# ScalarE's side work in an attention loop placed between the exponentials and the copy of each unit, and half of the mixed heads split two units sooner

## The edit

On ScalarE the weight rounding, the squares, the norm factor and the head splits of unit `w` stand after `att_exp(w + 1)` and before `att_copy(w)`, where they stood after `att_copy(w)`. The high parts of the four window-head tiles are made in unit 22 instead of 23, after a new semaphore (`x1_free`) tells that TensorE has read the old contents of `XH` for the last time; their low parts are all made by VectorE in unit 22 instead of 23 and 24, and the scaling takes two units instead of four. TensorE's `low_piece`s run in units 23 to 30 instead of 24 to 31; unit 31 has half of the first chunk of the high half of `w_out` (`high_chunk`), and the other half of it stands before the last product with the values. The last sum of squares stands after chunk 5 instead of chunk 4. Two roundings of weight panels come sooner: one in unit 27 instead of 28, one in unit 31 instead of behind the loop.

```diff
--- before.py
+++ after.py
@@ -427,6 +427,8 @@
                     mm.then_inc(once("fill1_half"), 1)
                 elif piece == 7:
                     mm.then_inc(panel_done, 1)
+                elif n in (44, 45):
+                    mm.then_inc(once("x1_free"), 1)
 
             def out_pass(o, p, t, c, c0, xh_first=False):
 
@@ -453,6 +455,17 @@
                 if half == 1:
                     mm.then_inc(panel_done if t % 4 == 3 else once("low_tile"), 1)
 
+            def high_chunk(c, tiles):
+
+                p = FIRST["out1"][0] + 2
+                if c == 4:
+                    pe.wait_ge(w_lo, p + 1)
+                    pe.wait_ge(once("att_logits"), 62 if tiles[0] == 0 else 64)
+                pe.wait_ge(once("mix_split"), c + 1)
+                for t in tiles:
+                    mm = out_pass(PG[:, t, :], p, t, c, 4)
+                return mm
+
             def swa_scores(w):
                 j, qb = divmod(w, NB)
                 if w >= 2:
@@ -543,9 +556,11 @@
                 if w < 23:
                     fill_piece(2 * w + 2)
                     fill_piece(2 * w + 3)
-                elif w >= 24:
-                    low_piece(2 * (w - 24))
-                    low_piece(2 * (w - 24) + 1)
+                elif w < 31:
+                    low_piece(2 * (w - 23))
+                    low_piece(2 * (w - 23) + 1)
+                else:
+                    high_chunk(4, (0, 1))
                 att_turn(w)
                 if w % NB == 0 and w >= NB:
                     swa_pv(w // NB - 1) if w <= 16 else diff_pv(w // NB - 5)
@@ -556,18 +571,12 @@
                     turn_values(t, 1)
                 if w >= 18 and w % NB == 2:
                     mix_sums((w - 18) // NB)
+            high_chunk(4, (2, 3))
             diff_pv(3)
-
-            p = FIRST["out1"][0] + 2
-            pe.wait_ge(w_lo, p + 1)
-            pe.wait_ge(once("att_logits"), 64)
-            for c in range(4, DC):
-                pe.wait_ge(once("mix_split"), c + 1)
-                for t in range(4):
-                    mm = out_pass(PG[:, t, :], p, t, c, 4)
-                if c == 4:
-                    mix_sums(4)
-            mm.then_inc(panel_done, 1)
+            high_chunk(5, range(4))
+            mix_sums(4)
+            high_chunk(6, range(4))
+            high_chunk(7, range(4)).then_inc(panel_done, 1)
             p = FIRST["out1"][0] + 3
             pe.wait_ge(w_lo, p + 1)
             acc, sq = once("n2_acc"), once("n2_sq")
@@ -891,8 +900,8 @@
                 for c in range(4) if k == 0 else [3 + k]:
                     act.activation(MSQ[:, c, :], MIX[:, c, :], ACT.Square).then_inc(once("mix_sq"), 1)
 
-            def mix_hi(k):
-                for c in range(4) if k == 0 else [3 + k]:
+            def mix_hi(k, tiles=None):
+                for c in tiles or [3 + k]:
                     act.wait_ge(once("mix_y"), c + 1)
                     act.activation(XH[:, c, :], MIX[:, c, :], ACT.Copy).then_inc(once("mix_hi"), 1)
 
@@ -901,25 +910,27 @@
             for w in range(32):
                 if w + 1 < 32:
                     att_exp(w + 1)
-                att_copy(w)
-                if w in (9, 10, 16, 17):
-                    copy_values({9: 1, 10: 2, 16: 3, 17: 4}[w], 1)
-                if w == 23:
-                    act.wait_ge(panel_done, FIRST["fill1"][0] + 6)
-                    mix_hi(0)
                 if w % NB == 3 and w <= 23:
                     hi_ahead(FIRST["fill1"][0] + w // NB)
+                if w == 22:
+                    for n in range(2):
+                        act.wait_ge(once("x1_free"), n + 1)
+                        mix_hi(0, (2 * n, 2 * n + 1))
+                if w == 27:
+                    hi_ahead(FIRST["out1"][0])
+                if w == 31:
+                    hi_ahead(FIRST["out1"][0] + 1)
                 if w >= 17 and w % NB == 1:
                     mix_square((w - 17) // NB)
                 if w >= 18 and w % NB == 3:
                     factor("mix", MR[:], 1, (w - 19) // NB + 1)
                 if w >= 25 and w % NB == 1:
                     mix_hi((w - 21) // NB)
-                if w == 28:
-                    hi_ahead(FIRST["out1"][0])
+                att_copy(w)
+                if w in (9, 10, 16, 17):
+                    copy_values({9: 1, 10: 2, 16: 3, 17: 4}[w], 1)
             mix_hi(3)
             mix_square(4)
-            hi_ahead(FIRST["out1"][0] + 1)
             factor("mix", MR[:], 1, 5)
             mix_hi(4)
             hi_ahead(FIRST["out1"][0] + 2)
@@ -1386,25 +1397,22 @@
             for w in range(32):
                 if w % 2 == 1 and w <= 23:
                     fill1_out(w // 4, 0 if w % 4 == 1 else 1)
-                if w == 24:
-                    mix_lo(0, (2, 3))
-                if w >= 25:
-                    low_out(w - 25)
+                if w >= 24:
+                    low_out(w - 24)
                 if w + 2 < 32:
                     att_logits(w + 2)
                 if w + 1 < 32:
                     att_probs(w + 1)
                 if w % NB == 1 and w >= 5:
                     swa_out(w // NB - 1) if w <= 17 else diff_out(w // NB - 5)
-                if 20 <= w < 24:
-                    mix_scale(0, [w - 20])
+                if w in (20, 21):
+                    mix_scale(0, (2 * w - 40, 2 * w - 39))
                 if w >= 24 and w % NB == 0:
                     mix_scale((w - 20) // NB)
-                if w == 23:
-                    mix_lo(0, (0, 1))
+                if w == 22:
+                    mix_lo(0, range(4))
                 if w >= 25 and w % NB == 1:
                     mix_lo((w - 21) // NB)
-            low_out(7)
             mix_scale(3)
             diff_out(3)
             mix_lo(3)
```

## What the kernel has to compute

```python
y_a = swa_sink_attention(q_a, k_a, v_a, sinks, slopes)        # 8 heads of 64, window 128
y_a = rms_norm(y_a, swa_out_g)                                 # over all 512 columns
# differential attention, causal, 4 heads, two maps each, values 128 wide
s = einsum("bqhmd,bkhmd->bhmqk", q_blk, k) * HEAD_DIM ** -0.5
s = where(dist >= 0, s - slopes * dist, -inf)
p = softmax(s, axis=-1)
out = einsum("bhqk,bkhe->bqhe", p[:, :, 0] - lam * p[:, :, 1], v)
y_b = rms_norm(out, subln_g) * (1.0 - lambda_init)             # over each head's 128
mix = concatenate([y_a, y_b], axis=-1)
x = x + rms_norm(mix @ w_out, attn_post_g)
h2 = rms_norm(x, ffn_pre_g)                                    # then the feed-forward part and the second layer
```

## The kernel as it stood

| | us |
|---|---|
| median of 3 executions | 1414.31 (1414.29 to 1415.37) |
| the profiled execution: its own time | 1412.3 |
| the profiled execution: its span | 1410.0 |
| TensorE busy in the span | 1330.9 (94%) |
| VectorE busy | 853.0 (60%) |
| ScalarE busy | 580.2 (41%) |
| GpSimd busy | 230.5 (16%) |
| mean granted TensorE clock | 0.977 of full speed |

### Its profile

One profiled execution on the slowest core, in us unless ns is written; L12 is line 12 of the kernel. 1 busy time (PEld: TensorE's weight loads), 2 busy tenths in 40 slices (PEclk: granted clock), 3 DMA queues, 4 the chain that ended last, 5 costly groups with the idle time before them and its releaser, 6 DMA issues.

```text
span 1410.0 us, 16190 instructions
## 1 busy us (share of the span) xinstructions
PE 1330.9 (94%) x6006; PEld 1037.7 (74%) x6006; DVE 853.0 (60%) x1471; ACT 580.2 (41%) x848; POOL 230.5 (16%) x181
## 2 busy tenths in 40 slices
PE   7999778899999999999999999899799989999996
PEld 6776556688888888888888767777568855657885
DVE  6455554688888378738853433569987256663242
ACT  5344645543443134323422334413555246654231
POOL 2222211000000000000000324320004511114451
PEclk9999989999999999999999999899999999999998
DMA  4211111023222222222222231412113210011411
GB/s 189 90 61 60 39 43 68 30 90 105 104 89 90 104 104 89 90 100 109 89 90 94 85 120 60 149 35 85 60 64 115 90 60 30 31 30 64 165 70 60
DMA packets 17785, 116.48 MB, mean 83 GB/s; under 512 B 1984, under 2 KB 2240, under 8 KB 4544
## 3 DMA queue, kind: packets, MB, share of 16 engines
q1 hardware_dynamic: 16320, 108.35, 21.6%
q10 hardware_dynamic: 1408, 7.37, 1.4%
HBM read 111.52 MB, written 4.19 MB: 82 GB/s over the span
## 4 chain that ended last, share of the span: by engine, by line
PE 79%; DVE 13%; ACT 4%; issue 2%; DMA 0%; ACTq 0%; DVEq 0%; SPq 0%
PE PG L337 20%; PE PG L338 20%; PE PG L339 20%; PE PX L424 5%; PE PX L690 3%; PE PG L719 2%; PE PX L599 1%; PE PX L729 1%; DVE MD L1576 1%; DVE XC L1602 1%; DVE WL L1197 1%; DVE MD L1594 1%; ACT WH L777 1%; PE PX L373 1%; DVE SM L1591 1%
## 5 line engine op out<-in xcount | busy, mean ns | idle before, releaser
L317 POOL TENSOR_TENSOR WL<-RAW,WH 128x512 fp32r<-128x512 f32 x168 | 227.2, 1385 | 1147.0 <-ACT WH L777 1147.0
L337 PE MATMUL PG<-XH,WH 128*128 128x512 f32 x992 | 392.6, 396 | 17.3 <-DVE WL L1197 9.3
L338 PE MATMUL PG<-XL,WH 128*128 128x512 f32 x992 | 387.8, 391 | 0.0
L339 PE MATMUL PG<-XH,WL 128*128 128x512 f32 x992 | 387.7, 391 | 0.0
L777 ACT ACTIVATE WH<-RAW 128x2048 fp32r<-128x2048 f32 x100 | 191.5, 1915 | 383.9 <-PE PG L339 374.9
L337 PEld LDWEIGHTS PG<-XH,WH 128*128 128x128 f32 x992 | 187.3, 189 | 64.6 <-DVE WL L1197 12.0
L338 PEld LDWEIGHTS PG<-XL,WH 128*128 128x128 f32 x992 | 187.4, 189 | 39.6 <-issue 1.4
L339 PEld LDWEIGHTS PG<-XH,WL 128*128 128x128 f32 x992 | 187.2, 189 | 39.5
L1197 DVE TENSOR_TENSOR WL<-RAW,WH 128x2048 fp32r<-128x2048 f32 x58 | 132.7, 2287 | 18.8 <-ACT WH L777 18.7
L337 PE MATMUL PG<-AH,WH 128*128 128x512 f32 x256 | 99.6, 389 | 0.0
L338 PE MATMUL PG<-AL,WH 128*128 128x512 f32 x256 | 99.6, 389 | 0.0
(11 more groups left out here) (292 smaller groups left out, 1963.9 us busy)
## 6 DMA issues: line engine op xcount, KB each, us to landing
RAW<-panels SPq DMA_DIRECT2D x100, 1024.0 KB, 4.7
x_spill<-XT ACTq DMA_DIRECT2D x1, 2048.0 KB, 6.3
XT<-x_spill ACTq DMA_DIRECT2D x1, 2048.0 KB, 7.7
outT<-SQ SPq DMA_DIRECT2D x4, 512.0 KB, 3.0
XT<-xT ACTq DMA_DIRECT2D x2, 512.0 KB, 6.4
XT<-xT SPq DMA_DIRECT2D x2, 512.0 KB, 9.1
RGW<-rgw ACTq DMA_DIRECT2D x1, 1024.0 KB, 4.8
UK<-uk ACTq DMA_DIRECT2D x1, 512.0 KB, 5.7
```

Of the source, the lines that this page charges most:

```text
L317: ins = pool.tensor_tensor(WL[:, s].rearrange("p a b -> p (a b)")[:, piece], RAW[:, s, piece], WH[:, s].rearrange("p a b -> p (a b)")[:, p ...
L337: pe.matmul(o, WH[:, s, c, ms], xh[:, c, :], start=(c == 0), stop=False)
L338: pe.matmul(o, WH[:, s, c, ms], xl[:, c, :], start=False, stop=False)
L339: mm = pe.matmul(o, WL[:, s, c, ms], xh[:, c, :], start=False, stop=(c == DC - 1))
```

## Forecast, written ahead of the run

From unit 19 to the attention loop's end, TensorE was taken to run through a chain over the other engines. About 19 us back in the loop less 4 at its end gave 15 us gain: 1399.5 us, range 1393 to 1406.

## Timing with the edit

Run time stayed within half a per cent, down by 0.35%.

| | before | changed |
|---|---|---|
| median of 15 executions each, us | 1410.06 (1406.91 to 1415.37) | 1405.9 (1402.01 to 1408.1) |
| ratio to before, 95% interval | | 0.9965 [0.9953, 0.9978] |
| span of the profiled execution, us | 1410.0 | 1404.1 |
| first matmul of the stage behind the attention, us | 262.79 | 255.47 |

The kernel is faster, by 4.9 us (1410.06 times 0.0035), a third of the 15 us that were forecast. The three first executions of the kernel before, from which the forecast counted, had a median of 1414.31; the larger set has 1410.06, so the absolute times say less than the ratio. The profiled execution of the kernel before took 1412.3 us, 2.2 us more than that median, so the two traces lie further apart (7.3 us at the first matmul of the next stage) than the medians do.

The account below looks back on a forecast made before the run.

Parts of the forecast that it names:

- the term for the loop: Attention loop from unit 19: about 19 us returned by moving rounding and norm factor ahead of ScalarE's copy.
- TensorE hangs on a chain over the other engines, with the norm factor in it: From unit 19, ScalarE's norm factor delays exponentials some 6 us; VectorE's normalization and bank emptying follow; TensorE waits 3.15 us.
- Rounding and norm factor of about 7 us fit into ScalarE's idle time before the copy: ScalarE, before a unit's copy: about 7 us of work moves into idle time, 5.97 us in the profile before.
- the waits for the bank nearly vanish: TensorE's PSUM bank waits in the loop: only about 2 us in unit 23 and 1 us around units 28 and 29 remain.
- About 2 us left in unit 23, where the bank waits behind four head splits: Unit 23: about 2 us of TensorE's bank wait stay, because the bank waits behind four head splits.
- 4 us given back at the end, by a late last copy and half clock behind it: Loop's end: last value product waits about 3 us instead of 0.69, perhaps 1.5 us half clock; 4 us subtracted.
- The way to the other side: Late copies in units 19, 23, 27, 31 stall next transposes 4 to 5 us; about 1419 us; slower had chance 0.03.
- 22 us of waits and fallen clock to be had: Between 144 and 222 us: TensorE idle 15.5 us, plus about 7 us lost to the lowered clock.

## Afterwards

### Why the prediction was wrong

The forecast was a gain of 15 us (19 back in the loop, 4 given up at its end), 1399.5 us; the change gave 4.9 us (ratio 0.9965, interval 0.9953 to 0.9978), 1405.9 us. The direction was right and the mechanism that it named is real; the term for the loop was far too large. The forecast also counted from 1414.31 us, the median of three executions, where fifteen have 1410.06, so the absolute 1405.9 us lies nearer to the forecast than the gain does.

**Main cause of the outcome.** The kernel is faster because ScalarE makes the norm factor and rounds the panel while it waits for a transpose, so that the exponentials no longer stand behind them. It is only a little faster because VectorE still empties the PSUM bank behind the low part of a head, which itself waits for ScalarE's square and split of that head. In the changed kernel TensorE waits 2.36 and 2.77 us for the bank in units 26 and 30. With VectorE's two low parts put behind the emptying and nothing else changed, these waits were 0.44 and 0.86 us, and the ratio to the kernel before went from 0.9965 to 0.9915 (interval 0.9893 to 0.9936), 7 us of the 10 that were missing. The two waits themselves are 3.8 us of that; the rest is TensorE's clock, and how much of it follows from the shorter waits stays open.

- *TensorE hangs on a chain over the other engines, with the norm factor in it:* right. With ScalarE's new order alone in the old kernel the waits in units 21, 25 and 29 (2.87, 3.15 and 1.10 us) went, and the kernel took 1403.0 us (ratio 0.9943), no less a gain than the whole change.
- *Rounding and norm factor of about 7 us fit into ScalarE's idle time before the copy:* they fit, but they are 5.8 us (144.14 to 149.90 us in the trace before), in an idle time of 5.97 us.
- *With that, "the waits for the bank nearly vanish", 19 us back:* this is the step that failed. Unit 30's transposes start 9.0 us sooner than before (205.28 and 214.31 us) with 2.8 us more of the low pieces done (12 matmuls at 0.23 us), so 11.8 us came back. The sum left 2 us in unit 23 and 1 us around units 28 and 29 and put the waits of units 26 and 30 at nothing; they measured 2.36 and 2.77 us. It left out that VectorE empties the bank behind a head's low part, that the low part waits for ScalarE's split, and that the split can't start before VectorE has copied the head out, which in turn stands behind the normalization of the next unit: in the changed kernel VectorE copies at 176.65, waits 1.22 us for ScalarE, makes the low part at 178.55 and empties the bank at 179.16, with TensorE idle since about 177.5. The kernel before had the same order on VectorE, and waits of 2.30 and 3.58 us at the same places: there VectorE stood 4.21 and 1.22 us for the split. The first was longer because the split stood behind a late copy, which the change cured; the second has the same 1.22 us in both kernels.
- *About 2 us left in unit 23, where the bank waits behind four head splits:* the wait was there (2.22 us), the half clock behind it was not in the sum: matmuls at 0.63 us each, some eight of them, one every 0.43 us where the full clock has one every 0.23 us, so about 1.6 us. Behind the wait of 2.77 us in unit 30 it was about as much again.
- *4 us given back at the end, by a late last copy and half clock behind it:* about right. From unit 30's transposes to the next stage the lead shrank from 11.8 to 7.3 us. The last value product waits 2.64 us for a copy that stands behind the rounding of a panel and the norm factor, and takes 4.12 instead of 2.42 us. With the rounding alone put behind that copy the wait was 0.93 us, the product took 2.42 us, and the kernel took 1402.2 us (ratio 0.994, interval 0.9917 to 0.9963, which overlaps the changed kernel's).
- *The work brought forward (heads split and low pieces one unit sooner, panels rounded sooner):* the sum has no term of its own for it, only that the low pieces no longer cover the end. With the work brought forward but ScalarE's old order the kernel took 1417.7 us (ratio 1.0052, interval 1.0038 to 1.0066), slower than before. So moving the work gave no gain by itself. A likely reason, which no run isolates, is that a piece of work that TensorE has one unit sooner doesn't help while the bank it goes into is not free.
- *The way to the other side, that late copies stall the next transposes by 4 to 5 us:* it didn't come. In the changed kernel no transpose shows a wait; with the new order alone one did, 1.73 us, behind the four head splits.
- *22 us of waits and fallen clock to be had:* borne out for the most part, though not by the change. With the low parts behind the emptying, the bank emptied first in unit 23, and the last rounding behind the last copy, the kernel took 1393.8 us (ratio 0.9886, interval 0.9869 to 0.9904), 16 us less than before, with 5.9 us of waits left of 18.6. The work is the same; three places in the order were worth more than twice the change itself.
- *What stays open:* whether the moved work costs anything on top of the new order. The new order alone has a median of 1403.0 us and the whole change 1405.9 us, and the next stage starts at 252.15 and 255.47 us, but the intervals of the two ratios (0.992 to 0.9965, 0.9953 to 0.9978) overlap.

### What to carry to other kernels

When one delay is taken out of a chain across engines, don't cancel every wait at its end: for each wait, write down the last two or three instructions ahead of the releaser in its own queue and when their inputs are there. A copy that frees a PSUM bank for TensorE should stand ahead of everything in its queue that waits for a third engine, as two moved lines here gave 7 us where moving whole blocks of work gave 5. Side work of an engine belongs where the engine idles, but look at the last copy of a loop by itself: here it came late behind such work, and TensorE waited 2.64 us for it.

### What the runs showed of the hardware

The same wait doesn't always cost the clock. In unit 23 TensorE waited 2.22 us in the changed kernel and its clock then fell to half (granted 0.92 over 144 to 165 us); with the last panel rounded later, which changes nothing up to there, it waited 2.22 us and kept the full clock (1.00). With the low parts moved behind the bank from unit 26 on, which changes nothing up to there either, it waited 2.23 us and the clock fell again. The wait of 2.36 us in unit 26 cost nothing, the one of 2.13 us before the last chunk cost seven matmuls at 0.63 us. So a wait between 2.1 and 2.8 us here is priced at its length plus, by chance, about 1.7 us (an estimate: eight matmuls 0.2 us further apart, or the value product at 4.12 instead of 2.42 us). The Trainium skill ("TensorE: Matmul & The Clock Gate", Part 1: The HAM clock gate) says that the gate looks at how busy the engine was in a window that runs freely and doesn't start with the kernel, so that the slow stretch varies from run to run; the runs with 2.22 and 2.23 us agree in that the slow stretch comes and goes.

The stretch behind the change varies as well. From the first matmul of the next stage to the end of the span no instruction differs between these kernels, and it took 1147.2 us before, 1148.6 in the changed kernel, 1147.0 to 1149.7 in the others. With differences of 5 us that is noise worth knowing.

A norm factor costs ScalarE 3.9 us (139.95 to 143.87 us in the changed kernel), of which two loads of a function table are 2 times 1.28 us. The Trainium skill ("ScalarE: Activation LUTs", What ACT_TABLE_LOAD costs) gives about 1283 ns for the load, which the trace has to the digit, and a drain of about 1380 ns on top; here the next activation starts 1.29 us after the load did, so no run shows that drain between them:

```profile
141.95 1.28 ACT L823 ACT_TABLE_LOAD   x1
143.24 0.63 ACT L823 ACTIVATE MR<-MR 128x512 f32<-128x512 f32 x1
```
